# Copying the up and down weight blocks to bf16 from their slots, without background conversions, and with five weight slots

**Profile.** One profiled execution on the slowest core, in us unless ns is written; L12 is line 12 of the kernel. 1 busy time (PEld: TensorE's weight loads), 2 busy tenths in 40 slices (PEclk: granted clock), 3 DMA queues, 4 the chain that ended last, 5 costly groups with the idle time before them and its releaser, 6 DMA issues.

```text
span 2212.8 us, 33831 instructions; the slowest of 8 cores (2180.3 to 2212.8 us)
## 1 busy us (share of the span) xinstructions
PE 2134.7 (96%) x11570; PEld 976.9 (44%) x11570; DVE 1069.3 (48%) x1453; ACT 908.0 (41%) x1442; POOL 650.5 (29%) x551
## 2 busy tenths in 40 slices
PE   6999999899899998989999999999999999999997
PEld 2444444344344443434444444444444444444456
DVE  2111363813346033721478547863687466743604
ACT  1111232463335532454335633572346334652473
POOL 1000040505424143603433134404450444130232
PEclk9999999999999999999999999999999999999999
DMA  9998659899769988787766656575657565545466
GB/s 150 135 153 147 189 153 198 217 176 203 160 214 201 199 212 195 184 197 202 233 212 178 189 187 213 168 205 178 197 179 208 186 180 186 174 151 174 151 212 227
DMA packets 114889, 413.40 MB, mean 187 GB/s; under 512 B 14624, under 2 KB 61984, under 8 KB 74784
## 3 DMA queue, kind: packets, MB, share of 16 engines
q1 hardware_dynamic: 89280, 301.05, 44.4%
q0 software_dynamic: 15072, 91.30, 24.7%
q10 hardware_dynamic: 10368, 18.88, 2.3%
HBM read 452.07 MB, written 58.79 MB: 231 GB/s over the span
## 4 chain that ended last, share of the span: by engine, by line
PE 78%; DMA 11%; DVE 5%; issue 2%; ACT 2%; POOL 1%; SPq 0%; ACTq 0%; DVEq 0%; POOLq 0%
PE ps L546 74%; DMA wsl<-wbf 5%; PE ps L594 4%; DMA wsl<-wblk 3%; DVE sgt L1029 2%; DMA wbf<-wsl 2%; DMA h<-wblk 1%; DMA u0d<-cvb 1%; POOL u L1237 0%; ACT tA L853 0%; POOL u L1234 0%; DVE cvb L1016 0%; DVE sgt L1025 0%; PE ps L604 0%; SPq L1327 0%
## 5 line engine op out<-in xcount | busy, mean ns | idle before, releaser
L546 PE MATMUL ps<-xbf,wsl 128*128 128x512 bf16 x2624 | 588.9, 381 | 26.8 <-DMA wsl<-wbf 21.0
L546 PE MATMUL ps<-bx,wsl 128*128 128x512 bf16 x2560 | 573.5, 380 | 12.7 <-DMA wsl<-wbf 9.9
L546 PE MATMUL ps<-h,wsl 128*128 128x512 bf16 (+1 forms) x2752 | 543.9, 359 | 2.8 <-DMA wsl<-wblk 2.2
L546 PEld LDWEIGHTS ps<-xbf,wsl 128*128 128x128 bf16 x2624 | 254.5, 98 | 341.7 <-issue 45.9
L546 PEld LDWEIGHTS ps<-bx,wsl 128*128 128x128 bf16 x2560 | 248.0, 98 | 324.1 <-issue 33.1
L546 PEld LDWEIGHTS ps<-h,wsl 128*128 128x128 bf16 x2752 | 269.0, 98 | 274.0 <-issue 4.2
L546 PE MATMUL ps<-xbf,h 128*128 128x512 bf16 x1024 | 226.4, 383 | 18.7 <-DMA h<-wblk 18.7
L1234 POOL TENSOR_TENSOR u<-u,mu 128x512 f32<-128x512 f32 x64 | 91.8, 1434 | 451.9 <-ACT mu L768 451.8
L981 DVE SCALAR_TENSOR_TENSOR u<-un,cwn_s,u 128x512 f32<-128x512 bf16 x224 | 195.8, 874 | 40.3 <-ACT u L751 20.1
L853 ACT ACTIVATE tA<-ps 128x512 f32<-128x512 f32 x256 | 151.5, 592 | 126.4 <-PE ps L546 101.1
L1046 DVE TENSOR_TENSOR tA<-ps,tA 128x512 f32<-128x512 f32 x128 | 86.6, 688 | 233.2 <-PE ps L546 200.2
(11 more groups left out here) (101 smaller groups left out, 1667.6 us busy)
## 6 DMA issues: line engine op xcount, KB each, us to landing
wsl<-wbf SPq DMA_DIRECT2D x227, 1024.0 KB, 6.1
wsl<-wblk POOLq DMA_DIRECT2D x37, 1024.0 KB, 15.2
rep<-u0d SPq DMA_DIRECT2D x256, 135.0 KB, 4.4
wbf<-wblk POOLq DMA_DIRECT2D x20, 1024.0 KB, 21.7
yblk<-res ACTq DMA_DIRECT2D x56, 256.0 KB, 5.0
xbf<-xblk POOLq DMA_DIRECT2D x13, 1024.0 KB, 16.0
wbf<-wsl SPq DMA_DIRECT2D x12, 1024.0 KB, 10.7
xft<-xblk POOLq DMA_DIRECT2D x32, 256.0 KB, 7.3
```

The costliest lines, as they stand in the source:

```text
L546: m = e.matmul(out, lhsT=l, rhs=r, start=start and k == 0, stop=stop and k == len(pairs) - 1)
```

**Starting point.**

| what | before |
| --- | --- |
| time, median of 3 runs | 2212.34 us (2210.24 to 2216.27) |
| the profiled execution's own time | 2214.34 us |
| span of its slowest core (core 4); of all cores | 2212.8 us; 2180.3 to 2212.8 us |
| TensorE matmuls busy, core 4 | 2134.7 us (96%) |
| VectorE, ScalarE, GpSimd busy | 1069.3, 908.0, 650.5 us |
| granted TensorE clock, core 4 (share of full speed) | 0.990 |
| DMA moved, mean | 413.40 MB, 187 GB/s |
| loads `wsl<-wbf`, issue to landing, median | 227 of 1024 KB, 6.1 us |
| loads `wsl<-wblk` | 37 of 1024 KB, 15.2 us |
| conversions `wbf<-wblk` | 20 of 1024 KB, 21.7 us |
| stores `wbf<-wsl` | 12 of 1024 KB, 10.7 us |

**Computes.**

```python
p = x @ w_in                     # [B_a | C_a | v_a | val_b | gate_b | g_a | g_b], 1024 columns each
y_a = (b_a * conv3_causal(c_a * v_a)) @ w_out_a
u   = conv31_causal(val_b * sigmoid(gate_b)) + conv_b_bias
y_b = silu(layernorm(u)) @ w_out_b
mix = (sigmoid(g_a) * y_a + sigmoid(g_b) * y_b) @ w_o
x1  = layernorm(alpha * x + mix)
y   = layernorm(alpha * x1 + square(relu(x1 @ w_up)) @ w_down)
```

**Patch.** Blocks UP0 to UP3 of w_up are now stored from their slots in pass 0, UP4 to UP7 and the down blocks DN0 to DN3 in pass 1, and DN4 to DN7 in pass 2. The ten background conversions of up and down blocks, issued by GpSimd in passes 1 and 2, are gone; the ten conversions of the first stage stay. So the conversions go from 20 to 10 and the stores from 12 to 22. UP7 is loaded from float32 in two passes where it was three, DN4 and DN5 in three where it was two: 38 such loads where there were 37. NS goes from 4 to 5, so each load is issued one block earlier.

```diff
-NS = 4
+NS = 5
...
-BACKGROUND.update({UP0 + k: 1 for k in range(4)})
-BACKGROUND.update({DN0 + k: 2 for k in range(6)})
-
-STORED = {b: 0 for b in range(S30 + 4, A0)}
-STORED.update({b: 1 for b in range(UP0 + 4, UP0 + 7)})
-STORED.update({b: 2 for b in (UP0 + 7, DN0 + 6, DN0 + 7)})
+
+STORED = {b: 0 for b in list(range(S30 + 4, A0)) + list(range(UP0, UP0 + 4))}
+STORED.update({b: 1 for b in range(UP0 + 4, DN0 + 4)})
+STORED.update({b: 2 for b in range(DN0 + 4, NBLK)})
...
-            if i in (1, 2) and j in (1, 5):
-                do("convert", (UP0 if i == 1 else DN0) + j // 5)
...
-                if i in (1, 2) and j in (1, 4):
-                    do("convert", (UP0 if i == 1 else DN0) + 2 + j // 4)
...
-            if i == 2 and f in (4, 16):
-                do("convert", DN0 + 4 + f // 16)
...
-    nc = bass.Bass("TRN2", target_bir_lowering=False)
+    nc = bass.Bass("TRN2", target_bir_lowering=False, dynamic_dma_scratch_size=8192)
...
-        copy_written = sems("copy_written", 16)
+        copy_written = sems("copy_written", 18)
...
-        glu_w_in = sems("glu_weights_in", 4)
+        glu_w_in = wct[0:4]
...
-        count_ld, count_ct, times = [0] * NS, [0] * NS, {}
+        count_ld, count_ct, times = [0] * NS, [16 * (k < 4) for k in range(NS)], {}
...
+        by_pool = [b for b in range(S30, NBLK) if b in BACKGROUND]
+        mixers = [b for b in range(S30, UP0) if b in STORED]
 
         def copied(blk):
 
-            if blk < UP0:
-                return copy_written[early.index(blk)], 16
-            return copy_written[late.index(blk)], 32
+            if blk in by_pool:
+                return copy_written[by_pool.index(blk)], 16
+            if blk in mixers:
+                return copy_written[10 + mixers.index(blk)], 16
+            k = (blk - UP0) % 8
+            return copy_written[10 + k], 16 * ((k < len(mixers)) + (blk - UP0) // 8 + 1)
```

More of the change, by code:

```diff
@@ L431, in build_nc @@
             uses.append(q)
-        early = [b for b in range(S30, UP0) if b in BACKGROUND] + [b for b in range(S30, UP0) if b in STORED]
-        late = [b for b in range(UP0, NBLK) if b in BACKGROUND] + [b for b in range(UP0, NBLK) if b in STORED]
+        by_pool = [b for b in range(S30, NBLK) if b in BACKGROUND]
+        mixers = [b for b in range(S30, UP0) if b in STORED]
         def copied(blk):
-            if blk < UP0:
-                return copy_written[early.index(blk)], 16
-            return copy_written[late.index(blk)], 32
+            if blk in by_pool:
[4 more added lines that the diff above has]
+            return copy_written[10 + k], 16 * ((k < len(mixers)) + (blk - UP0) // 8 + 1)
         banks, tA_ring, sq_ring = Ring(NBANK), Ring(4), Ring(2)
```

**Estimate beforehand.** TensorE was taken to bound the kernel almost everywhere, losing time only to late weights where the change acts. From 2212 us, 34 us saved and 14 us of new waits gave 2192 us, range 2174 to 2213.

**Effect.** About level: a run takes 0.45% less time than it did.

The changed kernel took 2207.57 us (median of 21 runs) where the kernel before took 2213.94 us beside it; the ratio is 0.9955, 95% interval 0.9938 to 0.9972, so some 10 us less. The forecast was 2192 us, 0.9% less; the time fell by half of that.

The account below looks back on a forecast made before the run.

Parts of the forecast that it names:

- The conversions made the copy loads late: Passes 0 to 2: without background conversions and with a block more lead, nearly all 31 us of copy-load waits are saved.
- New waits of 14 us behind the stores: Added stores, mostly in up and down stages of passes 0 and 1, bring 14 us of new waits over three passes.
- The estimate by turn-around: Pass 1: a stored slot takes 36 us to turn around against 34.6 us for five blocks, so eight blocks run just short.
- The sum: Whole kernel: 2212 us before, minus 34 us saved, plus 14 us of new waits, gives 2192 us.
- 34 us saved: Passes 0 to 2, one core: TensorE's waits for late weights, 30.9 us for bf16 copies and 2.9 us for float32 loads.
- Halved descriptor memory: GpSimd: the halved memory may hold it up, mostly off the critical path; no time was added to the sum for it.
- The other side: Passes 0 and 1: stores saturate transfers, all 46 us of extra traffic is waited for, ending near 2224 us; slower: chance 0.15.

**Why the time fell, and by half of what was forecast.**

**The main cause.** The change takes out ten background conversions that made the loads of bf16 copies late, and puts in ten stores that make the refilling of the slots late. With the conversions gone and no up or down block stored, the kernel took 0.9851 of before, 2178 us. The stores take most of that back: with them it is 0.9955. What stays is mainly a gain of the slowest core: the mean core's span hardly changed (2193.5 us after, 2192.5 and 2194.2 us in two sets of runs of the kernel before), while the slowest core's went from 2208.0 and 2209.9 to 2203.0 us. The cores now wait for weights about equally long, 12.9 to 22.1 us, where it had been 13.3 to 33.8 us; and before, the four cores with the shortest spans waited 13.3 to 23.3 us and the two with the longest 33.8 and 31.7 us.

**The conversions made the copy loads late: right.** TensorE's waits for copy loads, a mean of the cores, fell from 20.7 to 3.0 us. The missing conversions do it by themselves: with the new copies and four slots these waits were 4.0 us. In the kernel before, the loads were late because they landed slowly beside the conversions (29.18 us for one of them), and hardly because they were issued late: SyncE waited 0.2 us, a mean of the cores, for conversions to land. The fifth slot with the old conversions left 19.5 us, but other waits: its longer lead took away the 8.8 us of the s3 stages (gates and output projections) of passes 1 and 2, and in the up stage of pass 1, where a load can't be issued before its conversion has landed (7.8 us of waiting for SyncE), 2.2 us became 13.8. The forecast put both, conversions and lead, to the credit of the change as a whole.

**New waits of 14 us behind the stores: right.** They were 15.1 us as a mean of the cores, all for float32 loads, and none with the stores left out or cut to an eighth of their bytes. The estimate by turn-around pointed the right way too. It set 36 us for a store and the load that refills the slot against 5 x 6.92 = 34.6 us that five blocks last, so that five slots fall a little short. By the medians of all stores (19.4 us) and float32 loads (15.7 us) it came to 35 us; four blocks last 27.7 us, and with four slots the float32 waits were 25.0 us; with an eighth of the bytes it was 25 us, and no wait was left. But these medians take in the stores of mixer blocks. In the stages of the new stores they were longer, on core 6 36.7 + 19.8 = 57 us in pass 0 and 24.6 + 16.8 = 41 us in pass 1, and 6.9 and 5.9 us of the waits fell there (means of the cores). So the slots ran shorter than forecast, the sum of the two landings is a rough guide, and as the 14 us were not worked out from it, that they came so close is in part luck. The page "DMA: Bandwidth & Descriptors" of the Trainium skill (Issuing engines are not separate DMA queues) says that transfers issued by different engines run on the same 16 DMA engines and interleave. The traces agree: leaving out SyncE's stores shortened the median landing of GpSimd's float32 loads from 15.7 to 11.8 us.

**The sum: wrong.** The step that failed is the 34 us saved in 2212 - 34 + 14: these are the waits of core 4, the slowest core of one execution, and 14 us, which came out as what the mean core waits, were set against them. But the time is that of the slowest of eight cores, before and after. Before, the mean core waited 22.3 us and the worst 33.8; after, the mean waited 18.2, of which 3.0 for copies still, and the worst 22.1. Worst against worst gives 33.8 - 22.1 = 11.7 us, mean against mean 4.1 us; the sum mixed the two, and came to 20. Measured were some 10 us by the ratio, and 5 to 7 us by the mean span of the slowest core. That 11.7 us comes so close is in part luck: a us of waiting costs more than a us, as said next, and in the profiled pair the slowest core fell by 15.3 us, from 2212.8 to 2197.5. The profile of the kernel before had the sign of it: its eight cores ended between 2180.3 and 2212.8 us.

**A price left out.** A long wait costs more than its length, since the granted clock sinks and the matmuls after it are slower. In the changed kernel, core 6, pass 0 (start us, us, engine, tiles, count, idle before and what ended it; then a table of stretches with the granted clock third from the end):

```profile
477.52 5.35 PE L542 MATMUL ps<-bx,wsl 128*128 128x512 bf16 x24
487.29 10.96 PE L542 MATMUL ps<-bx,wsl 128*128 128x512 bf16 x40 [4.41 <-DMA wsl<-wblk]
```
```profile
475.00:490.00 15.00, 10.59 (x67) 4.19 (x66) 1.29 (x2) 6.62 (x11) 1.06 (x2) 0.83 1.02 186
490.00:505.00 15.00, 15.00 (x90) 6.35 (x88) 1.29 (x2) 9.78 (x16) 1.33 (x3) 0.94 0.92 211
```

After 4.41 us of waiting, 40 matmuls took 10.96 us; 40 such matmuls took 8.80 us just before on the same core (435.65 us). So the wait cost 2.2 us more. The page "TensorE: Matmul & The Clock Gate" of the Trainium skill (HAM oscillation — how this bites in real kernels) describes waits for DMA between groups of matmuls that throw the engine back to half its clock, and the trace agrees: in the wait of 16.31 us of the kernel with the fifth slot alone, on core 3, the granted clock stood at 0.52, the lower level of 1.2 GHz.

```profile
720.00:730.00 10.00, 0.00 (x0) 0.00 (x0) 0.00 (x0) 0.00 (x0) 0.00 (x0) 0.52 1.03 254
730.00:740.00 10.00, 7.07 (x23) 2.79 (x24) 0.00 (x0) 2.23 (x4) 0.00 (x0) 0.62 0.45 138
```

Leaving the stores out took 22.7 us off the mean core, of which 15 us are waits for weights. The mean granted clock of the eight cores rose with it from 0.993 to 0.996, so slower matmuls after waits are a part of the remainder. The profiled executions show how large a part: there the mean core's span is 21.6 us shorter without the stores, its waits for weights 15 us shorter, and the busy time of its matmuls 6.2 us shorter (2122.3 us against 2128.5). Over the 64 cores of the eight profiled kernels a straight line through waits and spans gives about 1.5 us of span for 1 us of waiting for weights, an estimate. The forecast's sum reckoned 1 for 1. The whole change did nothing for the clock: the mean was 0.993 before and after.

**Halved descriptor memory: right to leave out.** The forecast put it at nothing, and alone it measured 0.9991 (0.9975 to 1.0006).

**The fifth slot.** With the stores it is worth 0.6% (0.9955 with five slots against 1.0018 with four). Without them it is worth nothing (0.9851 against 0.9842), and with the old conversions it costs 0.4% (1.0042): there it took some waits away and made another longer. On balance it paid only for the time in which a stored slot turns around.

**The other side.** The way in which the forecast might fail, that passes 0 and 1 wait for all 46 us of added traffic and the time ends near 2224 us, did not happen: the new waits were 15.1 us, a third of it. A DMA share near 1.00 is no measure of them. Without the stores of up and down blocks the up and down stages of pass 0 had a share of 1.01 on core 0 and TensorE was busy there for 79.47 of 80 us.

**What to carry to other kernels.**

Where the time is that of the slowest core, read the waits in question on every core, and set the worst against the worst and the mean against the mean. A copy made from a resident buffer keeps that buffer busy until the store has landed: compare store plus reload, in the stage where it happens, with the number of buffers times the time that TensorE takes for one; here, with five slots, 41 and 57 us against 34.6 left waits. It is a rough guide: with an eighth of the bytes one stage still had 21.0 + 17.0 = 38 us on core 0, and no wait. More buffers also help a load that lands slowly (8.8 us of waits gone in two stages here), but they can't help a load that waits for its source to be written, and what they start earlier can fall beside it.

**What the runs showed of the hardware.**

On core 0 a store of 128 KB landed 10.7 us after its issue (median of the 16 stores of up and down blocks), the same 16 stores at 1024 KB after 21.1 us: an eighth of the bytes, and half of the time. An earlier issue can do harm: with five slots and the old conversions, float32 loads were issued one block sooner, one copy load in pass 1 took 35.51 us to land where it had been 23.7 us, and the kernel was 0.42% slower; that the one caused the other was read from the traces only. Halving GpSimd's descriptor memory made no difference that could be measured by itself (0.9991), though in the changed kernel GpSimd once spent 7.3 us in issuing a weight load, a wait that did not show with the halved memory and four slots. A wait for weights cost more than its length: 4.41 us made the next 40 matmuls 2.2 us longer.
